# Heads of a sparse-attention layer: the last values' products of a turn behind the first quad of the next

## The chip, the cores and the metric

One core of a Trainium2 chip runs the whole program. The metric is the device time of one execution in microseconds (us), as the median of several runs.

## The reference, cut to what matters

The program is one step of a two-layer decoder: a pooling layer, a shared projection of keys and values, and one layer of sparse attention, for 512 prompt rows and 8 sample rows. The change lies in the attention of the prompt rows. For each of 16 heads there are three branches (compressed, selected, window), each a softmax over keys and a product with values, gated and multiplied with silu(z):

```python
proj = h @ w_in
q = proj[..., :D_ATT]...
z = proj[..., D_ATT:(1 + N_BRANCH) * D_ATT]...
gates = jax.nn.sigmoid(proj[..., (1 + N_BRANCH) * D_ATT:]...)
...
o = jnp.stack([o_cmp, o_slc, o_win], axis=2)
y = jnp.sum(gates[..., None] * o * jax.nn.silu(z), axis=2).reshape(B, T, D_ATT)
return y @ w_out
```

With 512 rows all eight blocks of keys are selected, so that the selected branch is a causal attention over all rows.

## The kernel before

The kernel is written per engine, with explicit semaphores; each engine runs its own program in its own order. Dense products are made in float32 from two halves: ScalarE copies a block of weights to w_hi (L933), VectorE subtracts it from the raw block to w_lo (L1278), and TensorE makes three products of h_hi, h_lo with w_hi, w_lo (L2003). The unit is a "quad": 512 rows of the contraction for 256 output columns, 48 matmuls of 260 columns. HI and LO have two buffers, RAW has four.

The attention runs in 8 turns of two heads each. A turn on TensorE is 16 quads: four blocks (q, then z of the three branches) of four quads. Between the quads stand the attention's own small steps, for the six units u = 0 to 5 (branch u // 2, head u % 2) of the same turn:

- `scores(i, u)` behind quads 3, 5, ... 13;
- `turn(i, u)` (transposes of the probabilities) in the middle of quads 5, 7, ... 15;
- `values(i, u)` (product with the values, L2174 for the compressed branch, L2177 for the others, four instructions that show as eight matmul records) behind quads 6, 8, ... 14 for u = 0 to 4, and behind quad 15 for u = 5.

`values` on TensorE writes the bank O; `values` on VectorE multiplies O with z (L1690, or L1692 to a temporary), counts o_used, and adds to y (L1694). VectorE's `heads` has 17 steps in a turn; step s makes w_lo of the quad s + 1 first, and the last values came behind step 16. GpSimd's `head_loads(i)` waits until `c_done` has reached 6 i and then issues four transfers for the turn: v_group twice (L862), bias_heads (L864), vc_group (L869). They count `hd_in`, for which `scores(i, 0)` on TensorE and `softmax(i, 0)` on VectorE wait.

The turns are a loop in the program of each engine: `looped` writes turn 0 out, then a hardware loop (L129) over the others; on VectorE and ScalarE the last turn is written out too. `Own` (L96) lets an engine wait for its own instruction by a counter that must advance equally in each turn.

Of the kernel before, what the change touches and what calls it, by code (L numbers as in the profile page):

```python
# [17 lines left out]
ALU = mybir.AluOpType  # L18
# [71 lines left out]
def wait(eng, sem, value):  # L90

    if not (isinstance(value, int) and value <= 0):
        eng.wait_ge(sem, value)
# [30 lines left out]
def looped(eng, own, turns, body, head=1, tail=0):  # L124

    for i in range(head):
        own.turn(i, body)
    if turns > head + tail:
        with eng.Fori(head, turns - tail) as i:  # L129
            own.turn(i, body)  # L130
    for i in range(turns - tail, turns):
        own.turn(i, body)
    own.ended(turns)
# [48 lines left out]
def build(nc, ins, outs):  # L182
# [4 lines left out]
    with ExitStack() as ctx:  # L187
        def sem(name):
            return ctx.enter_context(nc.semaphore(name))
# [7 lines left out]
        def place(name, shape, dt=F32):  # L197
            n = int(np.prod(shape[1:])) * 4
            t = nc.alloc_sbuf_tensor_at(name, list(shape), dt, offset=cursor[0])
            cursor[0] += (n + 31) // 32 * 32  # L200
            return t
# [126 lines left out]
        TMP = place("o_times_z", [P, TP])  # L328
# [62 lines left out]
        def set_page(n, t):  # L391
            return SETS[n % NSET][t // 2][:, t % 2, :]
# [108 lines left out]
        pt_ready = sem("probs_T_ready")  # L501
        pt2_ready = sem("probs_T_rest_ready")
        c_done = sem("values_done")
        o_used = sem("values_used")
        s_dm = sem("sample_consts_ready")
        s_bd = sem("sample_bias_in")
# [19 lines left out]
        def vec(v, k):  # L526

            return VECT[:, v * KT + k:v * KT + k + 1]

        def halves(ap):  # L530
            return [ap[:, 0:HT], ap[:, HT:T]]

        def dyn(t, i, n=1):

            return t[:, bass.ds(i, n)] if not isinstance(i, int) else t[:, i:i + n]
# [734 lines left out]
        def _(dve):  # L1270
            o = Own(dve, own["dve"])
            V = nc.vector

            def lo(q, j):

                dve.wait_ge(hi_ready, 4 * q + j + 1)
                n = P if isinstance(q, int) and q == Q_G else 256
                V.tensor_tensor(LO[j % 2][:, :, 0:n], RAW[j][:, :, 0:n], HI[j % 2][:, :, 0:n].bitcast(F32), ALU.subtract).then_inc(lo_ready, 1)  # L1278
# [177 lines left out]
            for g, w in enumerate(WINDOWS):  # L1456
# [3 lines left out]
                last = V.scalar_tensor_tensor(out=us, in0=STMP[:, :, :], scalar=1.0 / w, in1=us, op0=ALU.mult, op1=ALU.subtract)  # L1460
# [16 lines left out]
            for n in range(8):  # L1477
# [5 lines left out]
                for mm in range(2):  # L1483
# [6 lines left out]
                    for half, h in enumerate(halves(Y[:, m, :])):  # L1490
                        last = V.scalar_tensor_tensor(out=h, in0=D[2 * mm + half][:, 0:HT], scalar=vec(4, m),
                                                      in1=halves(ZS[:, m, :])[half], op0=ALU.mult, op1=ALU.mult)
# [118 lines left out]
            for j in range(4):  # L1611
                last = V.memset(RAW[j][:, :, 48:P], 0.0)
# [61 lines left out]
            def turned(i, u):  # L1674

                n = 6 * i + u
                dve.wait_ge(b_done, n + 1)
                dve.wait_ge(c_done, n)
                V.tensor_copy(PT[:, 512:1024], S[1][:, :])  # L1679
                V.tensor_copy(PT[:, 1024:1280], S[2][:, 0:256]).then_inc(pt2_ready, 1)  # L1680

            def values(i, u):

                n, br, hh = 6 * i + u, u // 2, u % 2
                dve.wait_ge(c_done, n + 1)

                dve.wait_ge(acc_free, 2 * (D_H + 4 * i + br + 1) + hh + 1)
                y = dyn(Y, 2 * i + hh)[:, :, 0:TP].rearrange("p o t -> p (o t)")
                if br == 0:
                    V.tensor_tensor(y, O[:, :], ZB[:, br, hh, 0:TP], ALU.mult).then_inc(o_used, 1)  # L1690
                else:
                    V.tensor_tensor(TMP[:, :], O[:, :], ZB[:, br, hh, 0:TP], ALU.mult).then_inc(o_used, 1)  # L1692
                    dve.wait_ge(o_used, n + 1)
                    o(V.tensor_tensor(y, y, TMP[:, :], ALU.add))  # L1694

            def heads(i):
                for s in range(17):
                    if s < 15 or s == 15 and not (isinstance(i, int) and i == 7):
                        lo(Q_H + 4 * i + (s + 1) // 4, (s + 1) % 4)
                    if s >= 4 and s % 2 == 0 and s < 16:  # L1700
                        softmax(i, (s - 4) // 2)
                        factor(i, (s - 4) // 2)
                    if s >= 9 and s % 2 == 1:
                        turned(i, (s - 5) // 2)

                    if s >= 8 and s % 2 == 0:
                        values(i, (s - 8) // 2)
                values(i, 5)
            looped(dve, o, 8, heads, 1, 1)
            V.memset(STAT[:, 15:16], 0.0).then_inc(s_hd, 1)  # L1710

            dve.wait_ge(s_bd, 16 * 2)
# [107 lines left out]
            for br in (1, 0):  # L1820
# [6 lines left out]
                for g in range(NKV):  # L1827
                    last = V.tensor_tensor(spread(OM[:, :, :])[:, g], at[:, g], spread(SZD[:, 1 + br, :, :])[:, g], ALU.mult)
                o(last)
                last = V.tensor_tensor(yd, yd, OM[:, :, :], ALU.add)  # L1830
# [18 lines left out]
        def _(pe):  # L1849
            o = Own(pe, own["pe"])  # L1850
# [195 lines left out]
            for k4 in range(4):  # L2046
                if k4 >= 2:
                    pe.wait_ge(s_ute, k4 - 1)
                for k in range(4):
                    last = tr(S[k4 % 2][0:23, P * k:P * k + P], Y[:, 4 * k4 + k, TP - PB:T], ident)  # L2050
                last.then_inc(s_ut, 1)
            pe.wait_ge(s_sp, 16)
            for k in range(KT):
                last = mm_(O[:, 8 * k:8 * k + 8], SPN[:, P * k:P * k + P], CON[0:TS * PB, C_SELP + 8 * (k // 4):C_SELP + 8 * (k // 4) + 8],
                           start=True, stop=True)
# [5 lines left out]
            for n in range(8):  # L2061
# [4 lines left out]
                for mm in range(2):  # L2066
                    pe.wait_ge(acc_free, 2 * (D_MIX + n) + mm - 1)
                    for kk in range(4):
                        last = products(D[2 * mm:2 * mm + 2], n % 2, kk, mm, PHI[g % 2], PLO[g % 2], kk, kk == 0, kk == 3)
# [7 lines left out]
            for i, src in enumerate((KCF, VCF, KS, VF, KW, VF)):  # L2077
# [12 lines left out]
                for t in range(5):  # L2090
# [4 lines left out]
                    for g in range(NKV):  # L2095
                        last = tr(S[n % 2][0:rows, P * g:P * g + P], src[:, g, t * P:t * P + rows], ident)
# [10 lines left out]
            for j in range(4):  # L2107
                pe.wait_ge(lo_ready, 4 * Q_G + j + 1)
                pe.wait_ge(h_ready, 2 * KT + 4 * (j + 1))
                for kk in range(4):  # L2110
                    last = products(D[0:2], j % 2, kk, 0, HH, HL, 4 * j + kk, j == 0 and kk == 0, j == 3 and kk == 3)
# [5 lines left out]
            for t in range(NT):  # L2117
                last = tr(S[0][:, 48 * t:48 * t + 48], GF[:, P * t:P * t + P], ident[0:48, 0:48])
# [32 lines left out]
            def turn(i, u):  # L2151
                n = 6 * i + u
                pe.wait_ge(p_ready, n + 1)
                if u < 2:
                    for t in range(NT):
                        last = tr(S[0][0:NCMP, P * t:P * t + P], PR[:, NCMP * t:NCMP * t + NCMP], ident)
                else:

                    for b, at, j in ((0, 0, 0), (1, 0, 1), (1, 3, 3), (2, 0, 2)):
                        for t in range(j, NT):  # L2160
                            c = (at + t - j) * P
                            src = (W_AT[t] + j) * P
                            last = tr(S[b][:, c:c + P], PR[:, src:src + P], ident)  # L2163
                last.then_inc(b_done, 1)

            def values(i, u):
                n, br = 6 * i + u, u // 2
                pe.wait_ge(pt_ready, n + 1)
                if u >= 2:
                    pe.wait_ge(pt2_ready, 4 * i + u - 1)  # L2170

                wait(pe, o_used, n)
                if br == 0:
                    last = mm_(O[:, :], VCG[:, :], PT[0:NCMP, 0:512], start=True, stop=True)  # L2174
                else:
                    for j, at in ((0, 0), (1, 512), (2, 1024), (3, 512 + 384)):
                        last = mm_(O[:, P * j:512], VG[:, br - 1, j, :], PT[:, at:at + 512 - P * j], start=(j == 0), stop=(j == 3),  # L2177
                                   skip_group_check=True)
                last.then_inc(c_done, 1)

            def heads(i):
                for s in range(16):
                    u = (s - 5) // 2
                    quad(Q_H + 4 * i + s // 4, D_H + 4 * i + s // 4, s % 4, None,
                         (lambda: turn(i, u)) if s >= 5 and s % 2 == 1 else None)
                    if s >= 6 and s % 2 == 0:
                        values(i, (s - 6) // 2)
                    if s >= 3 and s % 2 == 1:
                        u = (s - 3) // 2
                        if u < 6:  # L2190
                            scores(i, u)
                values(i, 5)
            looped(pe, o, 8, heads)


            pe.wait_ge(acc_free, 2 * D_OB)
# [74 lines left out]
            for m in range(2 * TS):  # L2271
# [10 lines left out]
                for t in range(NPG):  # L2282
                    for g in range(NKV):
                        last = mm_(D[br][rows[g], 0:P], PPAD[m % 2][:, t, rows[g]], set_page(2 * TS + m, t)[:, P * g:P * g + P],
                                   start=False, stop=(b == TS - 1 and t == NPG - 1), skip_group_check=True)
# [4 lines left out]
                if m == 9 or m == 15:  # L2290
                    i = int(m == 15)
# [6 lines left out]
            for k4 in range(4):  # L2298
                pe.wait_ge(hf_ready, 2 * KT + 4 * (k4 + 1))
                for t in range(5):  # L2300
# [4 lines left out]
                    for k in range(4):  # L2305
                        last = tr(S[n % 2][0:rows, P * k:P * k + P], X[:, 4 * k4 + k, t * P:t * P + rows], ident)
# [20 lines left out]
```

## Time and profile before

| | us |
|---|---|
| median of 3 runs | 2544.88 (2542.1 to 2545.51) |
| the profiled execution | 2544.51 |
| its span | 2542.6 |
| TensorE busy | 2454.8 (97%) |
| VectorE, ScalarE, GpSimd busy | 909.5, 747.5, 372.8 |
| the eight turns of the heads | about 1270 to 2231 |
| mean granted TensorE clock | 0.989 |

Times in the rows are us from the start of the span unless they are marked ns. PE is TensorE's matmuls, PEld its weight loads, PEldq the instructions that TensorE's sequencer handles itself (branches, register operations); DVE is VectorE, ACT ScalarE, POOL GpSimd. An idle time in brackets stands before the instruction of the row, with what ended it; "issue" is none that the profile shows.

### The profile page before, as it was taken

What the parts mean: (1) busy time and instruction counts of PE and PEld (TensorE: products, weight loads), DVE (VectorE), ACT (ScalarE), POOL (GpSimd) and SP (SyncE); (2) the same over time, 40 slices, a digit from 0 to 9 for tenths busy, and PEclk for the clock granted to TensorE, in tenths of its full rate; (3) what the DMA queues carried; (4) which work ended last, traced back from release to release, by engine and by line L of the source; (5) the groups of instructions that cost most, each with busy time, mean ns of one, the idle gap of its engine ahead of it and who ended that gap; (6) DMA issues with size and microseconds to landing.
All of it is one profiled execution on the core that took longest, in us unless ns stands there. A gap on an engine that the chain in (4) does not pass through costs nothing.

```text
span 2542.6 us, 49315 instructions
## 1 busy us (share of the span) xinstructions
PE 2454.8 (97%) x20784; PEld 2281.5 (90%) x20784; DVE 909.5 (36%) x1669; ACT 747.5 (29%) x1243; POOL 372.8 (15%) x501
## 2 busy tenths in 40 slices
PE   7998999999999999999999999999999999998996
PEld 6887888888999999999999999999998989867995
DVE  1235111221263353332634333333334343454334
ACT  1125121111232231111533333343424243432223
POOL 2002000691000000010312020101111111213000
PEclk9999999999999999999999999999999999999998
DMA  9985867676553445553532322323232323396221
GB/s 328 332 301 194 257 221 229 190 231 220 179 177 120 128 170 185 177 199 101 157 92 76 84 78 76 85 72 91 69 91 68 93 63 96 125 352 235 91 91 67
DMA packets 323999, 393.48 MB, mean 155 GB/s; under 512 B 21046, under 2 KB 287542, under 8 KB 321922
## 3 DMA queue, kind: packets, MB, share of 16 engines
q1 hardware_dynamic: 308738, 328.72, 40.6%
q0 software_dynamic: 15072, 61.92, 7.1%
q8 instruction: 157, 2.57, 0.4%
q14 instruction: 32, 0.26, 0.0%
HBM read 369.96 MB, written 42.69 MB: 162 GB/s over the span
## 4 chain that ended last, share of the span: by engine, by line
PE 90%; DVE 3%; DMA 2%; ACT 2%; issue 2%; SPq 1%; POOL 0%; DVEq 0%; ACTq 0%; POOLq 0%
PE acc L2003 69%; PE work L1924 4%; PE out_acc L2177 3%; PE work L1871 2%; PE work L2146 2%; PE work L2163 1%; PE work L2208 1%; PE acc L1871 1%; PE work L1912 1%; PE out_acc L2174 1%; DMA ada<-in_w_ada 1%; PE acc L2221 1%; DMA out<-token_rows 1%; ACT probs L1183 1%; PE work L2140 1%
## 5 line engine op out<-in xcount | busy, mean ns | idle before, releaser
L2003 PE MATMUL acc<-h_hi,w_hi 128*128 128x260 f32 x4896 | 1009.2, 287 | 20.1 <-DVE w_lo L1278 11.2
L2003 PE MATMUL acc<-h_hi,w_lo 128*128 128x260 f32 x4896 | 988.6, 284 | 0.0
L2003 PE MATMUL acc<-h_lo,w_hi 128*128 128x260 f32 x4896 | 987.4, 283 | 0.0
L2003 PEld LDWEIGHTS acc<-h_hi,w_hi 128*128 128x128 f32 x4896 | 756.2, 189 | 60.7 <-issue 55.4
L1278 DVE TENSOR_TENSOR w_lo<-raw,w_hi 128x1024 fp32r<-128x1024 f32 (+1 forms) x316 | 403.9, 1279 | 1045.6 <-ACT w_hi L933 1041.1
L2003 PEld LDWEIGHTS acc<-h_hi,w_lo 128*128 128x128 f32 x4896 | 757.5, 189 | 0.0
L2003 PEld LDWEIGHTS acc<-h_lo,w_hi 128*128 128x128 f32 x4896 | 756.6, 189 | 0.0
L933 ACT ACTIVATE w_hi<-raw 128x1024 fp32r<-128x1024 f32 (+1 forms) x316 | 332.7, 1053 | 1131.0 <-PE acc L2003 1122.1
L884 POOL TENSOR_TENSOR probs<-probs,row_stats 128x128 f32<-128x128 f32 (+3 forms) x128 | 110.2, 891 | 451.4 <-DVE row_stats L1667 451.4
L1924 PE MATMUL work<-rows_T_early,w_c_early 128*128 128x124 f32 x960 | 114.2, 278 | 0.7 <-ACT rows_T_early L977 0.7
L1924 PEld LDWEIGHTS work<-rows_T_early,w_c_early 128*128 128x128 f32 x960 | 111.7, 195 | 1.1 <-DVE rows_T_early L1351 1.1
L1183 ACT ACTIVATE probs<-probs,row_stats 128x128 f32<-128x128 f32 (+3 forms) x128 | 70.5, 552 | 70.0 <-DVE row_stats L1656 70.0
L2177 PE MATMUL out_acc<-probs_T,v_group 128*128 128x512 f32 (+3 forms) x256 | 76.0, 440 | 0.7 <-DVE o_times_z L1692 0.2
L1871 PE MATMUL work<-ada,c_cols 128*32 128x256 f32 x1024 | 70.0, 391 | 6.2 <-DMA ada<-in_w_ada 3.5
L2177 PEld LDWEIGHTS out_acc<-probs_T,v_group 128*128 128x128 f32 x256 | 46.1, 189 | 29.4 <-issue 18.4
L1679 DVE COPY probs_T<-work 128x512 f32<-128x512 f32 x32 | 22.1, 692 | 108.6 <-PE work L2163 108.6
L1219 ACT ACTIVATE z_silu<-acc 128x260 f32<-128x260 f32 x96 | 31.7, 382 | 80.8 <-PE acc L2003 80.8
L1653 DVE CUSTOM_DVE_ANT_0 probs<-work,bias_heads 128x128 f32<-128x128 f32 (+3 forms) x128 | 55.0, 486 | 0.0
L1912 PE MATMUL work<-consts,pages_early 128*128 128x128 f32 x256 | 35.7, 285 | 16.2 <-DMA pages_early<-in_cache_k_cmp 14.0
L1871 PEld LDWEIGHTS work<-ada,c_cols 128*32 128x32 f32 x1024 | 27.0, 110 | 26.7 <-DMA ada<-in_w_ada 4.0
L977 ACT ACTIVATE rows_T_early<-work 128x512 f32<-128x512 f32 x32 | 19.1, 596 | 105.5 <-PE work L1912 105.5
L877 POOL TENSOR_TENSOR probs<-probs,row_stats 128x124 f32<-128x124 f32 x16 | 6.2, 391 | 295.8 <-DVE row_stats L1671 295.8
(325 smaller groups left out, 1852.0 us busy)
## 6 DMA issues: line engine op xcount, KB each, us to landing
ada<-in_w_ada SPq DMA_DIRECT2D x192, 512.0 KB, 4.7
raw<-in_w_in_b SPq DMA_DIRECT2D x128, 512.0 KB, 3.9
raw<-in_w_in_a SPq DMA_DIRECT2D x64, 512.0 KB, 5.0
raw<-in_w_kv SPq DMA_DIRECT2D x48, 512.0 KB, 3.5
raw<-in_w_out_a SPq DMA_DIRECT2D x32, 512.0 KB, 3.5
raw<-in_w_out_b SPq DMA_DIRECT2D x32, 512.0 KB, 3.3
x_scr<-x POOLq DMA_DIRECT2D x2, 4160.0 KB, 14.3
pages_early<-in_cache_k_cmp SPq DMA_DIRECT2D x32, 256.0 KB, 4.2
```

Of the source, the lines that this page charges most:

```text
L884: last = nc.gpsimd.tensor_tensor(PR[:, at:at + w], PR[:, at:at + w], STAT[:, 8 + t:9 + t].broadcast_to([P, w]), ALU.mult)
L933: nc.scalar.activation(HI[j % 2][:, :, 0:n], RAW[j][:, :, 0:n], ACT.Copy).then_inc(hi_ready, 1)
L1183: last = nc.scalar.activation(PR[:, at:at + w], PR[:, at:at + w], ACT.Exp, bias=STAT[:, t:t + 1], accum_out=STAT[:, 4 + t:5 + t])
L1219: nc.scalar.activation(ZB[:, blk - 1, mm, half * HT:(half + 1) * HT], D[2 * mm + half][:, 0:HT], ACT.Silu)
L1278: V.tensor_tensor(LO[j % 2][:, :, 0:n], RAW[j][:, :, 0:n], HI[j % 2][:, :, 0:n].bitcast(F32), ALU.subtract).then_inc(lo_ready, 1)
L1653: last = V.tensor_tensor_reduce(PR[:, at:at + w], where[t], BH[:, hh, (3 - t) * P:512], 1.0, -3e38, ALU.add, ALU.max, STAT[:, t:t + 1])
L1871: last = mm_((D[2], D[3], S[2])[min(s, 2)][32 * g:32 * g + 32, 256 * half:256 * half + 256], CTF[:, k, :], ADA[b][:, g, :], start=(k == 0) ...
L1912: last = tr(S[g % 2][:, P * t:P * t + P], pg[:, t, P * g:P * g + P], ident)
L1924: last = mm_((S[2] if bank == 2 else D[3])[:, 0:NKV * NCMP], w1[kv][:, l, :], at, start=(l == 0), stop=(l == CL - 1))
L2003: last = mm_(out[half][0:n, 0:HT], part[slot][:, kk, cols_], src[:, k, half * HT:(half + 1) * HT], start=(first and part is HI and src is ...
L2146: last = mm_(where[t], qs(t), kt_[:, :, 0:P * (t + 1)].rearrange("p o t -> p (o t)"), start=True, stop=True)
L2177: last = mm_(O[:, P * j:512], VG[:, br - 1, j, :], PT[:, at:at + 512 - P * j], start=(j == 0), stop=(j == 3), skip_group_check=True)
```

## The change

TensorE: `values(i, 5)` leaves the end of turn i. Turn i + 1 makes it behind its quad 0; for turn 7 it comes behind the loop. VectorE: the same step moves from behind step 16 to step 0 of the next turn, behind w_lo of quad 1. As the addition of unit 5 is then no longer made in the turn that it belongs to, it counts a new semaphore `y_last` in place of the engine's own counter.

```diff
@@ semaphores
+        y_last = sem("y_rows_of_turn_done")
@@ VectorE, values(i, u)
                     dve.wait_ge(o_used, n + 1)
-                    o(V.tensor_tensor(y, y, TMP[:, :], ALU.add))
+                    last = V.tensor_tensor(y, y, TMP[:, :], ALU.add)
+                    if u < 5:
+                        o(last)
+                    else:
+                        last.then_inc(y_last, 1)
+                        dve.wait_ge(y_last, i + 1)
@@ VectorE, heads(i)
                         lo(Q_H + 4 * i + (s + 1) // 4, (s + 1) % 4)
+                    if s == 0 and not (isinstance(i, int) and i == 0):
+                        values(i - 1, 5)
...
-                values(i, 5)
             looped(dve, o, 8, heads, 1, 1)
+            values(7, 5)
@@ TensorE, heads(i)
                          (lambda: turn(i, u)) if s >= 5 and s % 2 == 1 else None)
+                    if s == 0 and not (isinstance(i, int) and i == 0):
+                        values(i - 1, 5)
...
-                values(i, 5)
             looped(pe, o, 8, heads)
+            values(7, 5)
```

## Rows read from the trace of the kernel before

**Rows 1.** The page: busy time (part 1) and the chain by engine and line (part 4).
```profile
PE 2454.8 (97%) x20784; PEld 2281.5 (90%) x20784; DVE 909.5 (36%) x1669; ACT 747.5 (29%) x1243; POOL 372.8 (15%) x501
...
PE 90%; DVE 3%; DMA 2%; ACT 2%; issue 2%; SPq 1%; POOL 0%; DVEq 0%; ACTq 0%; POOLq 0%
```
**Rows 2.** Stretches, one turn of two loops: length, each engine's busy time (records), clock, DMA.
```profile
744.00:767.04 23.04, 23.04 (x194) 23.04 (x194) 9.25 (x14) 4.78 (x5) 3.32 (x6) 1.00 0.64 196
1509.30:1630.20 120.90, 119.78 (x901) 110.90 (x901) 45.68 (x105) 43.29 (x86) 17.59 (x23) 1.00 0.28 79
```
**Rows 3.** TensorE's timeline (start, length) at two borders; its group over six borders.
```profile
1386.73 2.32 PE L2177 MATMUL out_acc<-probs_T,v_group 128*128 128x512 f32 x8
1388.81 0.49 PE L2003 MATMUL acc<-h_hi,w_hi 128*128 128x260 f32 x2
...
1506.45 2.32 PE L2177 MATMUL out_acc<-probs_T,v_group 128*128 128x512 f32 x8
1509.33 0.50 PE L2003 MATMUL acc<-h_hi,w_hi 128*128 128x260 f32 x2 [0.56 <-issue]
...
L2003 PE MATMUL acc<-h_hi,w_hi 128*128 128x260 f32 x1745 | 361.8, 288 | 3.8 <-issue 3.8
```
**Rows 4.** Line L129 on TensorE: ns min/median/max; first and last start; then instruction packets.
```profile
L129 PEldq COMPARE_BRANCH  x3: 3363/3585/3668, 1505.7 to 1747.1; - x3
L129 PEldq COMPARE_BRANCH  x3: 3325/3330/3380, 1867.9 to 2108.9; - x3
...
L129 PEldq COMPARE_BRANCH  x6: 207/208/236, 787.9 to 903.2; - x6
...
L129 PEldq ALU_OP  x1: 32/32/32, 1505.6 to 1505.6; - x1
...
q8 instruction: 2, 0.03, 1.0%
```
**Rows 5.** Sequencer's records and the matmul that the first precedes.
```profile
L2153 PEldq ALU_OP  x1: 32/32/32, 1500.4 to 1500.4; - x1
...
1502.51 1.25 PE L2163 MATMUL work<-consts,probs 128*128 128x128 f32 x10
...
L2009 PEldq ALU_OP  x1: 36/36/36, 1513.0 to 1513.0; - x1
...
1715.93 5.75 PE acc L2003 x48
```
**Rows 6.** Timeline at another border: the values on TensorE, then ScalarE and VectorE.
```profile
1747.86 2.32 PE L2177 MATMUL out_acc<-probs_T,v_group 128*128 128x512 f32 x8
...
1748.69 1.06 ACT L933 ACTIVATE w_hi<-raw 128x1024 fp32r<-128x1024 f32 x1
...
1750.37 0.69 DVE L1692 TENSOR_TENSOR o_times_z<-out_acc,z_silu 128x512 f32<-128x512 f32 x1 [2.82 <-PE out_acc L2177]
1751.10 0.69 DVE L1694 TENSOR_TENSOR y<-y,o_times_z 128x512 f32 x1
1752.34 1.23 DVE L1278 TENSOR_TENSOR w_lo<-raw,w_hi 128x1024 fp32r<-128x1024 f32 x1 [0.55 <-DVE y L1694]
```
**Rows 7.** GpSimd's last issue, its landing time (transfers), TensorE's first scores (timeline, chain).
```profile
1753.12 0.54 POOL L869 DMA_DIRECT2D vc_group<-vc_scr  x1
...
vc_group<-vc_scr POOLq DMA_DIRECT2D x1, 15.5 KB, 4.8
...
1774.28 0.81 PE work L2140 x8
```
**Rows 8.** TensorE behind two longer idle times in the keys' stretch; stretch behind the second.
```profile
988.73 0.51 PE L2003 MATMUL acc<-h_hi,w_hi 128*128 128x260 f32 x2 [1.80 <-DVE w_lo L1278]
988.70:993.00 4.30, 4.27 (x35) 4.28 (x36) 1.11 (x1) 0.00 (x0) 0.16 (x1) 1.00 1.02 397
...
1041.83 0.60 PE L2003 MATMUL acc<-h_hi,w_hi 128*128 128x260 f32 x2 [2.05 <-DVE w_lo L1278]
1041.80:1046.00 4.20, 4.17 (x22) 4.17 (x23) 1.11 (x1) 0.00 (x0) 0.34 (x1) 0.59 1.05 406
```

## The prediction

> **What bounds the kernel now.** I began with the page: busy shares and the chain that ended last. TensorE is busy 97% of the span and carries 90% of the chain, mostly the dense products of L2003 [rows 1]. So a change to the order of work can only show where TensorE stands still, or where it makes TensorE stand still. I then took the stretches of the turns: 120.9 us for one turn, of which TensorE is busy 119.8, at the full clock (1.00, the level of 2.4 GHz) [rows 2]. About 1 us a turn is all that stands still. The timeline of TensorE says where: not before the values' products, but behind them, at the end of each turn. Between turns 0 and 1 the products of values(0,5) begin at 1386.73 and the next dense product at 1388.81, 2.08 us later, which is what these eight matmuls take. Between turns 1 and 2 the same two are 1506.45 and 1509.33, 2.88 us apart, so 0.80 us are lost [rows 3]. Six of the seven borders have this loss and one does not. The idle time before L2003 over those six is 3.8 us by the group's row; the idle printed at 1509.33 is 0.56 where the loss is 0.80, since ends are modelled 0.24 late, so the loss is 3.8 + 6 x 0.24 = 5.2 us [rows 3].
>
> No semaphore ends these waits ("issue"). The records of TensorE's own sequencer at L129, the line of the loop, show what does: six taken branches of 3.33 to 3.67 us each (3363, 3585, 3668 and 3325, 3330, 3380 ns, sum 20.65). Turn 0 enters the loop without a branch. The same branch in the loop of the pool's output product takes 0.21 us [rows 4]. That loop's turn has 194 matmul and 194 weight-load records; a turn of the heads has 901 of each [rows 2]. I read this as: the short body is still held on the chip when it jumps back, the long one has to be fetched again. Two 16 KB instruction packets move around the border at 1506 [rows 4]. The Trainium skill's "Runtime: NRT & Kernel Launch", section "Instruction fetch mechanics", says the same: a taken branch to code outside the two pages held forces a fetch; the trace agrees. The same section gives TensorE room for 2,048 instructions, by which this body might have stayed; the 3.3 us speak against that figure, and nothing in my sum uses it.
>
> **How much of a branch is hidden.** The sequencer runs ahead of the array. The ALU_OP of L2153, which comes right behind half a quad, is recorded at 1500.4, and the matmul it precedes starts at 1502.51: 2.1 us ahead. The ALU_OP of L2009 is at 1513.0; its quad began at 1509.33 and takes 5.75, so ends at 1515.08: 2.1 ahead, one quad after a border [rows 5, 3]. At 0.12 us a product (5.75 / 48) this is some 17 products. The branch begins about 0.1 us after its own ALU_OP (1505.6 and 1505.7), so with dense products alone in front of it, it would begin about 2.05 us before they run out. Now it begins at 1505.7, and quad 15 and values(i,5) last until 1506.45 + 2.08 = 1508.53: 2.85 us of cover. First product after the branch: 1509.33, which is 0.29 us after the branch ends (1505.68 + 3.363) [rows 3, 4].
>
> **The change, part by part.**
>
> *TensorE, the products moved.* The same eight matmuls run behind quad 0 instead of behind quad 15: 2.08 us either way, no gain. They no longer stand between quad 15 and the branch. So the branch begins 2.05 us before quad 15 ends, and the next product comes at (branch + 0.29) - 2.05 behind it. Over the six borders: 20.65 + 6 x 0.29 = 22.4; 22.4 - 6 x 2.05 = 10.1 us lost, where it was 5.2. The sum is **+4.9 us**: cover falls from 2.85 to 2.05, six times. The lead could be 2.0 or 2.1 (sequencer times are printed to 0.1 us): +-0.3 us. If all branches are like the shortest, 3.33, the loss is 6 x (3.62 - 2.05) = 9.4, +4.2 us; if all are like the longest, 3.67, it is 11.5, +6.3 us. I take the mean of the six, as nothing else in the fetch changes: the weights' transfers are in the trace ahead of and behind the border in both orders.
>
> *The waits of these products.* Their input is ready and their bank is free one quad sooner than asked, so the waits at L2168 to L2172 cost nothing. Before the change they cost the array nothing either (turn 0: no idle ahead of 1386.73 [rows 3]). The extra register work for i - 1 lies under the 2 us lead, which is back by the end of quad 0 [rows 5]; uncovered it would be tenths of a us a turn.
>
> *VectorE.* w_lo of quad 1 now comes ahead of the last multiply and add. Before, it began at 1752.34, behind them. Let T be the end of quad 15, 1747.86 at the border shown [rows 6]. Afterwards w_hi ends at T + 1.9 (1748.69 + 1.06), w_lo at T + 3.2, and quad 1 begins at T + 1.7 + 5.75 + 2.1 = T + 9.5. The multiply and the add (1750.37 to 1751.79, 1.42 us) follow c_done at T + 9.6 and end near T + 11.4; w_lo of quad 2 waits behind them and ends near T + 12.8, against T + 15.3 when quad 2 starts [rows 6]. Margin 2.5 us, hidden; were it gone, TensorE would wait for each us beyond it. The wait on y_last replaces one on the engine's own counter. ScalarE waits for o_used of the turn before only at z of block 1, seven quads on. SyncE's loads hang on w_lo, the one of quad 1 about 1 us earlier, that of quad 2 later, four quads before use.
>
> *GpSimd and its queue.* head_loads waits for c_done of 6 i, so its four transfers start behind the moved products: c_done goes from T + 2.1 to about T + 9.6, 7.5 us later. Before, the last issue was at 1753.12 and took 4.8 us to land, 1757.9, or T + 10.1; it becomes T + 17.6. The first user on TensorE is scores(i,0), at 1774.28, T + 26.4 [rows 7]. 8.8 us of margin, and nothing of GpSimd waits in between. Cost nothing; late by more, the wait would fall on TensorE one for one.
>
> *Peeled ends.* values(7,5) behind the loop runs where it ran.
>
> **Time.** The profiled execution took 2544.51; plus 4.9 is 2549.4. The median of the runs shown is 0.4 above that execution, so 2549.8.
>
> **Rivals.**
>
> 1. *The branch is not a fetch of fixed length but waits until the array has drained*: at the first border it ends 0.3 us behind the values' last matmul (1509.04 and 1506.45 + 2.32). Then the loss stays 0.9 a border and the time is the old one, 2544.9. For it: that nearness. Against: the short loop's branches take 0.21 us with the same 2 us still in the queue [rows 4, 5], and two instruction packets move there.
>
> 2. *The sequencer can be much further ahead, and hides the fetch.* It would take 3.7 us of lead instead of 2.05; then all 5.2 us go and the time is 2544.9 - 5.2 = 2539.7, faster. It decides only if the 2 us are no limit of the queue but of the places I read. Both places, far apart, show 2.1 [rows 5]. The Trainium skill's "TensorE: Matmul & The Clock Gate", its table of the chip, gives the queue 64 entries; at two a product and 0.12 us that would be an estimated 3.8 us, enough to hide the fetch. The trace shows 2.1, and the 5.2 us already lost speak against the rule.
>
> 3. *The longer pause lowers TensorE's clock.* The idle before the next product would grow from 0.56 to about 1.5 us. In the stretch of the shared keys, an idle of 1.80 left the clock at full, one of 2.05 was followed by a clock of 0.59 over 4.2 us (the level of 1.2 GHz for most of it) [rows 8]. That cost about (1 - 0.59) x 4.2 = 1.7 us. At all six borders: +10 us more, 2560. Against it: 1.5 is under both, in a stretch otherwise without any idle. It decides from somewhere above 1.8.
>
> 4. *Something runs out of margin*: the head's data or w_lo of quad 2. One us each time would add 7, 2557. The margins of 8.8 and 2.5 us are against it. A jump target that now lies near the end of a fetched block would also stand here.
>
> **How the numbers follow.** Main case 0.72, drain 0.11, clock 0.08, deep queue 0.04, margins and the rest 0.05. The main case alone spans 2549.1 to 2551.2 by the branch lengths, and 2547.5 to 2552.5 with the spread of the runs (2542.1 to 2545.5). The range must reach the drain case: 2544.5 to 2553.0, leaving out the clock, the deep queue and most of the rest, 0.16. 0.2% of this kernel is 5.1 us, about what its measurement can tell from no change. The main case is just under this line, so I split it 0.33 slower and 0.39 within. Slower: 0.33 + 0.08 + 0.03 = 0.44; within: 0.39 + 0.11 + 0.01 = 0.51; faster: 0.04 + 0.01 = 0.05.
>
> **What would show it.** In the changed kernel's trace: six taken branches at L129 of 3.3 to 3.7 us; each beginning 2.0 us before the last dense products run out; an idle of about 1.5 us before the first L2003 of turns 2 to 7, in sum about 8.7 where it was 3.8; no idle behind the moved values; the clock still 1.00. Branches of 2.5 us would mean the drain rival, no idle at all the deep queue, a clock under 1.00 the third, a releaser other than "issue" at L2140 or L2003 the fourth. Branches that are longer or shorter for a reason of their own would make my size wrong.

## The result, and the profile after

The changed kernel takes 2551.06 us (median of 13 runs, 2546.07 to 2556.7), the kernel before in the same comparison 2543.0. The ratio is 1.0031, with a 95% interval of 1.0023 to 1.0038: 7.9 us slower (5.9 to 9.7). A second comparison (e9 below) gave 1.0033 (1.0022 to 1.0043).

Where it went can be read from the same views as before. First the records of TensorE's sequencer at the loop's line, in the changed kernel (ns min/median/max, first and last start), to be held against [rows 4]:

```profile
L129 PEldq COMPARE_BRANCH  x3: 3312/3356/3435, 1506.9 to 1749.9; - x3
L129 PEldq COMPARE_BRANCH  x3: 3345/3720/3770, 1871.3 to 2114.5; - x3
```

Then the group of the dense products over the six borders, against [rows 3]:

```profile
L2011 PE MATMUL acc<-h_hi,w_hi 128*128 128x260 f32 x1738 | 361.4, 289 | 9.5 <-ACT z_silu_sample L1222 5.8 <-issue 3.7
```

L2011 is the L2003 of before. Six branches again, 20.9 us in sum where they were 20.65. But TensorE's idle time ahead of the dense products is 9.5 us where it was 3.8. With the late ends of the model (0.16 here, 0.24 where the values' products stand in front) the loss at the six borders is 10.5 us; it was 5.2. The name z_silu_sample for part of it is the profile's inference, the last thing that had signalled; at the border shown next ScalarE was done with it (1752.86) 0.6 us before TensorE went on.

The timeline of that border, on TensorE, VectorE, GpSimd and TensorE again (start, length):

```profile
1753.50 0.51 PE L2011 MATMUL acc<-h_hi,w_hi 128*128 128x260 f32 x2 [1.41 <-ACT z_silu_sample L1222]
1759.35 2.32 PE L2185 MATMUL out_acc<-probs_T,v_group 128*128 128x512 f32 x8
...
1753.86 1.22 DVE L1279 TENSOR_TENSOR w_lo<-raw,w_hi 128x1024 fp32r<-128x1024 f32 x1 [2.25 <-ACT w_hi L934]
1761.84 0.69 DVE L1693 TENSOR_TENSOR o_times_z<-out_acc,z_silu 128x512 f32<-128x512 f32 x1 [6.76 <-PE out_acc L2185]
...
1763.52 1.23 DVE L1279 TENSOR_TENSOR w_lo<-raw,w_hi 128x1024 fp32r<-128x1024 f32 x1
...
1764.62 0.54 POOL L870 DMA_DIRECT2D vc_group<-vc_scr  x1
...
1778.83 0.97 PE L2148 MATMUL work<-kc_prompt_T,q_heads 128*128 x8
```

The products (L2185) come behind quad 0 without a wait. VectorE's w_lo of quad 2 ends at 1764.75, and quad 2 begins at 1753.50 + 5.75 + 2.1 + 5.75 = 1767.1: 2.3 us of margin. GpSimd's last issue, at 1764.62, lands 4.2 us later, 10.0 us ahead of the first scores. So both margins held [rows 6, 7].

At the sixth border something else happened. TensorE's timeline:

```profile
2118.57 0.50 PE L2011 MATMUL acc<-h_hi,w_hi 128*128 128x260 f32 x2 [1.87 <-issue]
```

And stretches of 5 us behind the sixth and the fifth border (length, busy times with records, then the clock):

```profile
2118.50:2123.50 5.00, 4.93 (x28) 4.93 (x29) 1.18 (x1) 0.00 (x0) 0.00 (x0) 0.66 0.42 108
1996.70:2001.70 5.00, 4.95 (x41) 4.96 (x42) 1.22 (x1) 0.00 (x0) 0.00 (x0) 1.00 0.39 108
```

Behind an idle time of 1.87 us the granted clock was at its lower level for part of the stretch (0.66 in the mean), and 28 matmuls ran where 41 ran at the full clock: 13 x 0.12 = 1.5 us. In the kernel before no border has this, and in this profile of the changed one no other border.

The heads' stretch, from its first dense product to the start of values(7,5), was 1269.32 to 2229.51, 960.2 us; it is 1271.85 to 2239.22, 967.4. The 7.2 us are 5.3 at the borders, about 1.5 of clock, and 0.1 for each of six borders: a dense product that follows the values starts 0.1 us late, as does the first one behind the border. Before, these were one and the same start. (The three parts are rounded and make 7.4.) This execution was the slowest of the 13: its span of 2554.8 is 12.2 us longer than the one before. The other 5.0 us lie outside the heads, 2.5 us before them and 2.5 us behind, where the order of work is the same; what made them is not shown.

### The profile page after: what moved, and what is told of

It is laid out like the page before. It is cut to its first block, busy times and chain, and to the rows that moved or that the text cites. A ratio compares the mean times of both kernels' runs of the same rounds, so it can differ in the third digit from the quotient of the medians.

```text
span 2554.8 us, 49323 instructions
## 1 busy us (share of the span) xinstructions
PE 2459.6 (96%) x20784; PEld 2285.4 (89%) x20784; DVE 909.8 (36%) x1669; ACT 747.4 (29%) x1243; POOL 373.2 (15%) x501
## 4 chain that ended last, share of the span: by engine, by line
PE 90%; DVE 4%; ACT 2%; DMA 2%; issue 2%; SPq 1%; POOL 0%; DVEq 0%; ACTq 0%; POOLq 0%
PE acc L2011 69%; PE work L1932 4%; PE out_acc L2185 3%; PE work L1879 2%; PE work L2154 2%; PE work L2171 1%; PE work L2218 1%; PE work L1920 1%; PE acc L1879 1%; PE out_acc L2182 1%; PE acc L2231 1%; DMA out<-token_rows 1%; ACT probs L1184 1%; DMA ada<-in_w_ada 1%; PE work L2148 1%
## 5 line engine op out<-in xcount | busy, mean ns | idle before, releaser
L2011 PE MATMUL acc<-h_hi,w_hi 128*128 128x260 f32 x4896 | 1010.2, 288 | 26.0 <-DVE w_lo L1279 11.3
L2011 PE MATMUL acc<-h_hi,w_lo 128*128 128x260 f32 x4896 | 988.8, 284 | 0.0
L2011 PE MATMUL acc<-h_lo,w_hi 128*128 128x260 f32 x4896 | 987.5, 283 | 0.0
L2011 PEld LDWEIGHTS acc<-h_hi,w_hi 128*128 128x128 f32 x4896 | 756.6, 190 | 66.3 <-issue 54.1
L2011 PEld LDWEIGHTS acc<-h_hi,w_lo 128*128 128x128 f32 x4896 | 757.6, 189 | 0.0
L2011 PEld LDWEIGHTS acc<-h_lo,w_hi 128*128 128x128 f32 x4896 | 756.8, 189 | 0.0
L2185 PE MATMUL out_acc<-probs_T,v_group 128*128 128x512 f32 (+3 forms) x256 | 76.0, 440 | 0.7 <-DVE o_times_z L1693 0.2
L2185 PEld LDWEIGHTS out_acc<-probs_T,v_group 128*128 128x128 f32 x256 | 46.1, 189 | 29.4 <-issue 18.4
L1920 PEld LDWEIGHTS work<-consts,pages_early 128*128 128x128 f32 x256 | 31.1, 151 | 21.9 <-issue 17.0
```

What stands on the lines that cost most here:

```text
L1920: last = tr(S[g % 2][:, P * t:P * t + P], pg[:, t, P * g:P * g + P], ident)
L2011: last = mm_(out[half][0:n, 0:HT], part[slot][:, kk, cols_], src[:, k, half * HT:(half + 1) * HT], start=(first and part is HI and src is ...
```

## The experiments

All comparisons are with the kernel before on the same chip, in the same job. "Heads" is the stretch above, read from one profile each; the time is from all runs.

| run | what | ratio (95%) | heads, us | taken branches, us each |
|---|---|---|---|---|
| before | | 1 | 960.2 | 6, 3.33 to 3.67 |
| changed | | 1.0031 (1.0023 to 1.0038) | 967.4 | 6, 3.31 to 3.77 |
| e1 | VectorE's half alone | 0.9999 (0.9990 to 1.0008) | 960.3 | 6, 3.31 to 3.71 |
| e2 | before, no loop on TensorE | 0.9979 (0.9968 to 0.9989) | 954.9 | none |
| e3 | changed, no loop on TensorE | 0.9988 (0.9979 to 0.9997) | 957.9 | none |
| e4 | changed order, border behind the values | 1.0019 (1.0010 to 1.0028) | 961.3 | 5, 4.07 to 4.40 |
| e5 | before, queue drained at the border | 1.0113 (1.0091 to 1.0136) | 992.8 | 6, 3.31 to 3.85 |
| e6 | TensorE's half alone | 1.0176 (1.0156 to 1.0196) | 1002.9 | 6, 3.37 to 3.89 |
| e7 | before, loop 34 places on | one run, 2547.25 | 962.7 | 6, 3.37 to 3.74 |
| e8 | before, loop 60 places on | one run, 2547.44 | 967.7 | 6, 3.32 to 4.10 |
| e9 | changed, again | 1.0033 (1.0022 to 1.0043) | 969.5 | 6, 3.41 to 3.92 |
| e10 | changed, two turns a pass | 0.9995 (0.9986 to 1.0005) | 960.4 | 2, 3.54 and 3.93 |
| e11 | e4, 34 places on | 1.0008 (0.9999 to 1.0017) | 962.1 | 5, 4.20 to 4.66 |
| e12 | e4, 120 places on | 1.0011 (1.0002 to 1.0020) | 964.4 | 5, 4.28 to 4.85 |

**e1, VectorE's half alone.** The diff of the change without its part on TensorE.

> VectorE's half of the change alone: its last multiply and add of a turn come behind w_lo of quad 1, TensorE keeps values(i,5) behind quad 15. Theory A (the cost is the cover that TensorE's loop branch lost): TensorE's borders are as before, an idle of 0.5 to 0.9 us each, and the time is that of before within 1.5 us. Theory B (VectorE's new order delays w_lo or the bank): some of the 8 us, at least 2, shows here, with VectorE as the releaser of idle time on TensorE.

No difference, and TensorE's idle at the borders is 4.0 us (it was 3.8). The profile puts 1.8 of it down to VectorE's w_lo, which now signals just before the border ends; the branches there took 3.7 us, so the name is again a guess. VectorE's order costs nothing: theory B falls.

**e2 and e3, no loop on TensorE.**

```diff
-            looped(pe, o, 8, heads)
+            looped(pe, o, 8, heads, 8)
```

> The kernel before with TensorE's eight turns written out, no loop on that engine and so no taken branch. Theory A: the 5.2 us lost at six borders go, ratio about 0.998 (-5.2 us); no idle before the first dense product of any turn. Rival: straight code of that length has fetch stalls of its own, or the idle at the borders is something of the work's order; then the borders' idle stays and the time is the same.

> The changed kernel with TensorE's turns written out. Theory A: with no branch there is nothing to cover, so the order of the products hardly matters: -5.2 us, plus about 0.1 us a turn for one more change from small products to dense ones (a dense product that follows them starts 0.1 us late), so -4.6 against before and within 1 us of e2_before_no_loop. Theory B (the moved products themselves cost): 8 us above e2_before_no_loop, +2.7 against before.

e2 won 5.3 us (2.8 to 8.1), where 5.2 were forecast, and the heads' stretch is 5.3 us shorter. At the border between turns 1 and 2 the dense product now follows the values with no idle time; the group over all borders has none either. TensorE's timeline of e2:

```profile
1506.47 2.32 PE L2177 MATMUL out_acc<-probs_T,v_group 128*128 128x512 f32 x8
1508.55 0.49 PE L2003 MATMUL acc<-h_hi,w_hi 128*128 128x260 f32 x2
```

The group of its dense products over the borders:

```profile
L2003 PE MATMUL acc<-h_hi,w_hi 128*128 128x260 f32 x1761 | 365.3, 288 | 0.0
```

So the whole loss at the borders is the branch. In e3 the turns two to seven last 119.73 to 119.76 us, in e2 119.72 to 119.76. Without the loop the order makes no difference, not even the 0.1 us a turn that I expected: in straight code there is one late start a turn either way, and only the border makes it two. e3's stretch is 3.0 us longer than e2's for one event in turn 0: an idle of 1.31 us within straight dense products (1293.04, "issue"), and a low clock behind it, worth about 1.5 us. By the packets it is a fetch too. TensorE's instruction packets mostly start 13 to 20 us apart, but in e3 none starts between 1260.8 and 1290.6, and the late one lands at 1291.58, 1.5 us before TensorE goes on. In e2 the same packet is as late (1289.1, behind one at 1260.5) and lands at 1290.14, just in time for no idle. So straight code can stall on a fetch as well, and the order of work did not make this packet late; what did, in both kernels without the loop and in none with it, stays open. The intervals of e2 and e3 overlap.

**e4, the border moved.** The changed order of work, but the pass of TensorE's loop starts with quad 1:

```diff
             def heads(i):
-                for s in range(16):
-                    ...
+                for s in range(1, 16):
+                    one(i, s)
+                if not (isinstance(i, int) and i == 7):
+                    one(i + 1, 0)
+                values(i, 5)
-            looped(pe, o, 8, heads)
-            values(7, 5)
+            one(0, 0)
+            looped(pe, o, 8, heads, 1, 1)
```

> The changed order of work, kept exactly, but TensorE's loop starts one quad later, so that the border of the loop lies behind values(i,5) again and the branch has these products as cover. It has five taken branches instead of six. Theory A: each border loses 0.9 us as in the kernel before and not 1.7, the extra change to dense products goes too, so the time is -0.9 us against before (ratio 0.9997) and the clock stays full at the borders. Theory B (the order of work costs): it stays near the changed kernel, +7 us.

The expectation missed: +4.8 us (2.5 to 7.1), and not -0.9. The cover did come back: the branch began 3.1 to 3.2 us before the queue ran out (2.85 in the kernel before). But the branches were 0.8 us longer in the mean, as the sequencer's records of e4 show:

```profile
L129 PEldq COMPARE_BRANCH  x5: 4065/4307/4401, 1510.3 to 1994.3; - x5
```

So each border lost 1.1 to 1.4 us, 6.5 in sum at five (5.3 us of printed idle), and the heads' stretch is 1.1 us over that of before. The remaining 3.7 us of the median lie outside the heads or in other executions, and are not settled.

Why the branches were longer, the DMA's view shows for 2 us from a branch (busy share in 40 slices, then queues); first e4, then the kernel before:

```profile
DMA  9739467666996879999989999989897542291111
...
q1 hardware_dynamic: 465, 0.46, 75.1%
q8 instruction: 1, 0.02, 3.0%
```

```profile
DMA  0000000000000000000009000000000000000000
...
q8 instruction: 1, 0.02, 3.9%
```

In the kernel before, the fetch of 16 KB is alone on the DMA, 1 us after the branch began. In e4 it shares it with a block of weights (issued at 1872.04, the branch at 1873.5), and at the five borders its packet starts 1.7 to 2.0 us after the branch. All taken branches of these runs agree. From the start of the branch to the landing of its packet, the busy share of the DMA with other transfers was 0.51 to 0.62 in each of the 15 of e4, e11 and e12, which took 4.07 to 4.85 us, and 0.02 at most in the 50 others, which took 3.31 to 4.10. That is a regularity in the traces; no run took the weights away to test it.

**e7, e8, e11, e12: the loop's place in its block.** They test another reason for e4's long branches. Waits that are long satisfied are put ahead of the quads of turn 0, which moves the loop's first instruction. The diff is that of e8; e7 and e11 have 5 in place of 10, e12 has 20:

```diff
+                    if isinstance(i, int) and s < 12:
+                        for _ in range(10):
+                            pe.wait_ge(gt_ready, 1)
                     quad(
```

> The kernel before with 60 instructions more on TensorE's sequencer in turn 0 (waits that are long satisfied, five ahead of each of twelve quads, hidden by the sequencer's lead), so that the loop's first instruction lies 60 places further on. Theory A2, formed after e4_border_moved, whose branches took 4.1 to 4.4 us: the length of the fetch depends on where the loop begins within a 16 KB block of 256 instructions. Then the six branches here have another length than 3.3 to 3.7. Rival: e4's longer branches come from its own code at the border; then they stay 3.3 to 3.7.

> As e7_shift60 with 120 instructions, ten ahead of each of twelve quads. Theory A2: another length again, and one of the two near the 4.1 to 4.4 of e4_border_moved. Rival: 3.3 to 3.7 as in the kernel before.

> e4_border_moved with 60 long satisfied waits in turn 0, so that its loop begins some 60 places further on in its block. In e4 the fetch began 1.7 to 2.0 us after the branch, in the others at 1.0, and its blocks' times say that the loop began near the start of a block there. If that place made it late: branches of 3.3 to 3.7 us again, 0.4 to 0.8 us lost at each of five borders, -2.5 us against before. Rival (something in e4's own border makes the fetch late): 4.1 to 4.4 us again, and the time of e4.

> As e11 with 240 waits, twenty ahead of each of twelve quads. The traces of e7, e8 and e11 show that the compiler joins two such waits in one instruction (31, 55 and 32 records more, where 60, 120 and 60 were written), so e11 moved the loop's start by 32 places alone; this moves it by some 120, half a block of 256. If the place in the block made e4's fetch late: five branches of 3.3 to 3.7 us, heads' stretch about 958, -2 us against before. Rival (the border's own place or code): branches of 4.1 to 4.7 us as in e4 and e11, the heads' stretch 961 to 962, +1 to +5 us.

Over the whole trace TensorE's sequencer has 34, 60, 34 and 120 records more in e7, e8, e11 and e12, a little other than the counts in the last text. A block is a packet of 16 KB, some 256 instructions: from 1268 to 2232 us in e2, without a loop on TensorE, there are 14,578 records of TensorE and 57 packets in the queue of its instructions (q8).

The lengths do not follow the place: 3.3 to 3.7 in e7, five of six within that in e8 (one of 4.10), and 4.2 to 4.85 in e11 and e12, though e12 moved by some 120 places, about half a block. So the long branches belong to the border of e4 and not to its place; A2 falls. e8 showed another thing. TensorE's timeline behind its first border:

```profile
1504.27 0.50 PE L2003 MATMUL acc<-h_hi,w_hi 128*128 128x260 f32 x2 [0.76 <-issue]
1507.53 0.40 PE L2003 MATMUL acc<-h_lo,w_hi 128*128 128x260 f32 x2 [1.31 <-issue]
```

All six borders have this second idle time, 0.79 to 1.31 us, and the heads' stretch is 7.5 us longer. I read it as a jump to near the end of a block, whose next block isn't there yet, and the packets bear this out. A second packet starts 0.7 to 1.1 us after the end of the branch; the idle time stands behind the same 31 recorded instructions at each border, and ends 1.2 to 1.4 us after that packet has landed. The kernel before and the changed one fetch this second packet too, but have no such idle time.

**e5, the queue drained.**

```diff
                 values(i, 5)
+                pe.wait_ge(c_done, 6 * i + 6)
```

> The kernel before, but TensorE waits at the end of each turn until values(i,5) are counted as done, so nothing is left in its queue when the branch is reached: cover 0 instead of 2.8 us. Theory A (the branch is a fetch of fixed length and only what is queued hides it): branches keep their 3.3 to 3.7 us, each border loses 4.2 us (0.4 for the wait, 3.45, 0.3) where it lost 0.9, +20 us; and if a longer idle lowers the clock, up to 1.4 us more at each border, +28 in all. Rival (the branch's length is the time until the array has drained): branches of under 0.5 us, less than 3 us more in all.

+28.8 us (23 to 35), as forecast. The branches keep their length with nothing left to drain (3.31 to 3.85), and the border loses what they take; the sequencer's records of e5:

```profile
L129 PEldq COMPARE_BRANCH  x6: 3305/3418/3848, 1507.2 to 2136.5; - x6
```

TensorE's timeline at its third border:

```profile
1761.84 0.50 PE L2003 MATMUL acc<-h_hi,w_hi 128*128 128x260 f32 x2 [3.73 <-DVE w_lo L1278]
```

The stretch of 5 us behind it, with a clock of 0.66:

```profile
1761.80:1766.80 5.00, 4.96 (x28) 4.97 (x29) 0.00 (x0) 0.00 (x0) 0.00 (x0) 0.66 0.74 244
```

The drain rival falls. Behind each of the six idle times of 3.7 to 4.3 us the clock was low.

**e6, TensorE's half alone.** The diff of the change without its part on VectorE.

> TensorE's half of the change alone: its products move behind quad 0, VectorE still takes them ahead of w_lo of quad 1. All theories: w_lo of quad 1 then waits for products that TensorE makes just ahead of quad 1, so TensorE waits for 0.4 + 1.4 + 0.5 + 1.3 = 3.6 us at seven borders, +25 us, plus the 5 of the lost cover, and the clock falls behind some of these waits: +30 to +45 us. It shows what VectorE's half is for.

+45 us (40 to 50), the upper end. The wait for w_lo of quad 1, at the third border, in TensorE's timeline of e6:

```profile
1649.88 0.80 PE L2003 MATMUL acc<-h_hi,w_hi 128*128 128x260 f32 x2 [3.46 <-DVE w_lo L1278]
```

The stretch of 5 us behind it, with a clock of 0.50:

```profile
1649.80:1654.80 5.00, 4.92 (x22) 4.92 (x23) 1.17 (x2) 0.00 (x0) 0.11 (x1) 0.50 0.94 299
```

Seven such waits of 3.0 to 3.5 us, all followed by a low clock. Together with e1 this says that VectorE's half costs nothing and is what makes TensorE's half bearable.

**e9, the changed kernel again.**

> The changed kernel once more, for a second profile and beside the two below. Theory A with the clock as a part: six idle times of 1.4 to 1.9 us, the heads' stretch 5.9 us longer than before (5.2 at the borders, 0.1 a border for one more late start of dense products) plus 1.4 us for each border whose idle is followed by a low clock, of which there may be none to three. Time +5 to +9 us.

+8.4 us. The heads' stretch is 9.3 us longer than before: 11.2 lost at the borders (5.2 before), 0.6 of late starts, and two low clocks. The idle times were 1.51 to 2.02; the clock fell behind the longest two, 1.86 and 2.02. The fifth border in TensorE's timeline:

```profile
1994.40 0.51 PE L2011 MATMUL acc<-h_hi,w_hi 128*128 128x260 f32 x2 [2.02 <-issue]
```

Over the 5 us behind it (1994.3 to 1999.3) the clock was 0.66 in the mean and 28 matmuls ran, as behind the sixth border of the first profile.

**e10, two turns in one pass.**

```diff
-            looped(pe, o, 8, heads)
+            def two_turns(k):
+                heads(2 * k)
+                heads(2 * k + 1)
+            looped(pe, o, 4, two_turns)
```

> The changed order with two turns in one pass of TensorE's loop: two taken branches instead of six. Theory A: two borders of 1.7 us are left, 3.4 us lost where the kernel before loses 5.2 at six, so -1.6 us against before and -6 to -8 against the changed kernel; a second stall of about 1 us behind a border may come with the new place of the loop's start in its block. Rival (the order itself costs in each turn): no more than 2 us below the changed kernel.

-1.3 us (-3.6 to 1.3), and 9 to 10 us under the changed kernel's two ratios, with its order untouched. The heads' stretch is 960.4; e2's 954.9, 4.0 at two borders, 0.2 of late starts and a low clock behind the first of them (its idle 2.0) make 960.6. So the number of branches decides here, and the order of work only through what it leaves as their cover.

## Why the prediction was right, and where it was small

The range, 2544.5 to 2553.0, held the time, 2551.06. The forecast was 4.9 us, and 2549.8; measured were 7.9 (5.9 to 9.7). That the forecast of the time missed by 1.3 us only, where that of the change missed by 3.0, is luck: the kernel before took 2543.0 in that comparison, where I had 2544.9. I had the change within 0.2% slightly likelier than slower; it is slower, by 0.31%. The mechanism is the one that I gave; the sum lacked two terms, the second late start and the clock.

- *What bounds the kernel, and that only the six borders lose time.* Right. e2 took all of it away.
- *The branch is a fetch of fixed length.* Right that it is a fetch, and the first rival (drain) falls: e5 drained the queue, and the branches stayed. In all 65 taken branches of these runs one 16 KB packet lands 1.33 to 1.51 us before the branch ends. The length is not quite fixed: without other transfers it was 3.31 to 4.10 us, as the packet started late (at four of them 1.4 to 1.6 us after the branch, else 0.9 to 1.1) or took longer (0.9 to 1.6 us). Why, stays open. The changed kernel drew two of the longer ones, 3.72 and 3.77, beyond the 3.67 that my sum went up to.
- *Cover falls from 2.85 to 2.05 us.* Right, and the trace says why: between the start and the end of a taken branch 27 records of TensorE (matmuls and weight loads) start in the kernel before, at each of the six borders, and 32 or 33 in the changed one. Fewer records make the longer cover, as the values' wide ones last longer. From the branch to the end of quad 15 the changed kernel has 1.91 us to the last product's start at every border, 2.03 with that product. The loss at the borders rose by 5.3 us in the first profile (the sum was 4.9 with the same branches, which were 0.3 longer) and by 5.9 in the second, whose branches took 21.6 us.
- *"2.08 us either way, no gain"*, for the moved products. Too small by 0.1 us a border: TensorE's restart behind the branch and the dense start behind the values had been one late start and became two. 0.6 us.
- *Printed idle of about 8.7 us.* A slip: I took off 0.24 us a border for the late ends, which is the figure behind the values' products. Behind dense products it is 0.16, which makes 9.1; measured are 9.5. The forecast of the time doesn't use it.
- *The waits, VectorE, GpSimd: cost nothing.* Right, by e1 and the margins of the profile after: 2.3 us for w_lo of quad 2, where I had 2.5, and 10.0 for the head's data, where I had 8.8.
- *The third rival, the clock.* I gave it 0.08 as a thing that strikes at all borders or none, from an idle of somewhere above 1.8, and wrote that the clock would still be 1.00. It is a part of the main case: it struck at one border of six and at two of six, 1.5 us each, behind idle times of 1.86 to 2.02. That is the term I left out, 1.5 to 3 us, because the branches differ in length and the idle, 1.6 to 1.7 in the mean, reaches 2.0 behind the longest.
- *The fourth, a loop's start near the end of a block.* Not here, but real: e8.
- *The second, a deeper lead.* No: 1.91 us to the last product's start at all six borders of the changed kernel, in both profiles.

## What to carry to other kernels

A loop with a long body (1,802 matmuls and weight loads here) costs a fetch at each pass, where one of 388 did not; the limit between them was not measured. What hides the fetch is the time that the instructions already queued will take. Look at what stands just ahead of the branch: the values' wide products made a cover of 2.85 us, dense products alone one of 2.05. A step that seems free to move (its inputs early, its consumers late) is not free if it is the cover of a branch, and where a few microseconds matter the loop itself is the thing to remove: e2, one argument changed, has the lowest ratio of all here (0.9979; e3's interval overlaps with its).

## What the runs showed of the hardware that I had not expected

- The 16 KB packet takes 0.9 to 1.6 us, but the branch lasts 3.3 to 4.1: its packet starts about 1.0 us after the branch begins (at 4 of 50 borders 1.4 to 1.6), and 1.3 to 1.5 us pass after it lands. With data transfers under way it starts 1.7 to 2.5 us after, and the branch takes up to 4.85 (e12).
- A jump to near the end of a block stalls twice (e8, 0.8 to 1.3 us more at each border). Straight code can stall on a late packet too (e3, 1.31 us).
- The clock was low behind idle times of 1.86, 1.87, 2.02 and 2.04 us, once behind one of 1.31 (e3), and not behind others of 1.82 (changed) and 1.98 (e6): the length alone doesn't tell.
